# Softmax normalisation moved from the probabilities to the finished head pairs

## The diff under test

The multiplication on POOL is dropped: the probabilities go into the transposes unnormalised. VectorE writes the inverted sums of a pair's four units into `inverse` (4 columns for each of the two heads) and, after the fourth, turns it in blocks of 32x32. The sync engine stores the eight rows in DRAM by four transfers and, by two more, spreads each head's row of 512 over 64 partitions of `norm`. Four steps after that fourth inversion VectorE multiplies the finished PSUM bank by `norm` into a raw tile in SBUF; ScalarE rounds this tile and POOL (for the last pair VectorE) makes the rest. In `mix2` POOL now also rounds the latent and rope tiles. Each reciprocal is now followed by a wait of VectorE on itself (`ch.link`).

```diff
@@ -1277,7 +1286,7 @@
                         mm.then_inc(scores_ready, 1)
                 if 0 <= s - BEHIND < n:
                     u, g = units[s - BEHIND], c.units + s - BEHIND
-                    pe.wait_ge(probs_scaled, g + 1)
+                    pe.wait_ge(probs_ready, g + 1)
                     if u["rows"]:
                         if g:
                             pe.wait_ge(copied_a, g)
@@ -1315,7 +1324,7 @@
                     pe.wait_ge(copied_b, g + 1)
                     hd = c.heads + u["head"]
                     if u["n"] == 0 and hd >= 2:
-                        pe.wait_ge(head_split, hd - 1)
+                        pe.wait_ge(head_normed, hd - 1)
                     if s - BEHIND - 1 in ready:
                         pe.wait_ge(*ready[s - BEHIND - 1])
                     many = u["keys"] // P
@@ -1342,8 +1351,6 @@
                     u, g = units[s], c.units + s
                     r = red[:, g % 4, :]
                     dve.wait_ge(scores_ready, g + 1)
-                    if g >= 4:
-                        dve.wait_ge(probs_scaled, g - 3)
                     ch.link(dve.reduce_max(r[:, 0:2], scores[g % 2][:, :, 0:u["keys"]], mybir.AxisListType.X))
                     if u["nsink"] is not None:
                         ch.link(dve.scalar_tensor_tensor(out=r[:, 2:4], in0=r[:, 0:2], scalar=-u["scale"], in1=u["nsink"],
@@ -1360,7 +1367,14 @@
                     dve.wait_ge(probs_ready, g + 1)
                     if u["nsink"] is not None:
                         ch.link(dve.tensor_tensor(r[:, 4:6], r[:, 4:6], r[:, 6:8], ALU.add))
-                    dve.reciprocal(r[:, 8:10], r[:, 4:6]).then_inc(sums_inverted, 1)
+                    hd = c.heads + u["head"]
+                    if u["n"] == 0 and hd >= 2:
+                        dve.wait_ge(inverse_stored[hd % 2], 64 * (hd // 2))
+                    if hd < 2:
+                        dve.wait_ge(pool_made, 3)
+                    ch.link(dve.reciprocal(inverse[:, hd % 2, 0:8].rearrange("p (a n) -> p a n", n=4)[:, :, u["n"]], r[:, 4:6]))
+                    if u["n"] == 3:
+                        dve.transpose(inverse_t[:, hd % 2, :], inverse[:, hd % 2, :]).then_inc(sums_turned, 1)
                 if 0 <= s - BEHIND < n:
                     u, g = units[s - BEHIND], c.units + s - BEHIND
                     dve.wait_ge(turned_b, g + 1)
@@ -1370,13 +1384,17 @@
                 e = s - BEHIND - 2
                 if 0 <= e < n and units[e]["n"] == 3:
                     u, hd = units[e], c.heads + units[e]["head"]
-                    dve.wait_ge(head_rounded, hd + 1)
-                    dve.tensor_tensor(u["lo"], bank[HEADS[hd % 2]][:], u["hi"].bitcast(F32), ALU.subtract)\
-                       .then_inc(head_split, 1)
+                    dve.wait_ge(attended, c.units + e + 1)
+                    dve.wait_ge(inverse_spread[hd % 2], 32 * (hd // 2 + 1))
+                    dve.tensor_tensor(u["raw"], bank[HEADS[hd % 2]][:], u["norm"], ALU.mult).then_inc(head_normed, 1)
+                    if e == n - 1:
+                        dve.wait_ge(head_split, hd)
+                        dve.wait_ge(head_rounded, hd + 1)
+                        dve.tensor_tensor(u["lo"], u["raw"], u["hi"].bitcast(F32), ALU.subtract).then_inc(head_split, 1)
 
         def attend_act(act, c, units, turned, extra=()):
             n = len(units)
-            for s in range(n + BEHIND + 2):
+            for s in range(n + BEHIND + 3):
                 if 0 <= s - BEHIND < n:
                     u, g = units[s - BEHIND], c.units + s - BEHIND
                     act.wait_ge(turned_a, g + 1)
@@ -1399,22 +1417,44 @@
                     ins.then_inc(probs_ready, 1)
                 if s in extra:
                     extra[s]()
-                e = s - BEHIND - 1
+                e = s - BEHIND - 2
                 if 0 <= e < n and units[e]["n"] == 3:
-                    u, g, hd = units[e], c.units + e, c.heads + units[e]["head"]
-                    act.wait_ge(attended, g + 1)
-                    act.activation(u["hi"], bank[HEADS[hd % 2]][:], ACT.Copy).then_inc(head_rounded, 1)
+                    u, hd = units[e], c.heads + units[e]["head"]
+                    act.wait_ge(head_normed, hd + 1)
+                    act.activation(u["hi"], u["raw"], ACT.Copy).then_inc(head_rounded, 1)
 
         def attend_pool(pool, c, units, extra=()):
 
-            for s, u in enumerate(units):
-                g = c.units + s
+            for s in range(len(units) + BEHIND + 1):
                 if s in extra:
                     extra[s]()
-                pool.wait_ge(sums_inverted, g + 1)
-                p = pbuf[:, g % 4, :, 0:u["keys"]]
-                pool.tensor_tensor(p, p, red[:, g % 4, 8:10].unsqueeze(2).broadcast_to([P, 2, u["keys"]]), ALU.mult)\
-                    .then_inc(probs_scaled, 1)
+                e = s - BEHIND - 2
+                if 0 <= e < len(units) - 1 and units[e]["n"] == 3:
+                    u, hd = units[e], c.heads + units[e]["head"]
+                    pool.wait_ge(head_rounded, hd + 1)
+                    pool.tensor_tensor(u["lo"], u["raw"], u["hi"].bitcast(F32), ALU.subtract).then_inc(head_split, 1)
+
+        def attend_sp(sp, c, units):
+
+            for u in units:
+                if u["n"] != 3:
+                    continue
+                hd = c.heads + u["head"]
+                h, nth = hd % 2, hd // 2 + 1
+                sp.wait_ge(sums_turned, hd + 1)
+                if nth > 1:
+                    sp.wait_ge(inverse_spread[h], 32 * (nth - 1))
+                for b in range(4):
+                    sp.dma_start(inverse_rows[h, :, 32 * b:32 * (b + 1)], inverse_t[32 * b:32 * b + 8, h, :])\
+                      .then_inc(inverse_stored[h], 16)
+                sp.wait_ge(inverse_stored[h], 64 * nth)
+                if hd:
+                    sp.wait_ge(head_normed, hd - u["apart"])
+                if u["ropes"]:
+                    sp.wait_ge(rope_split, len(ROPES) * (c.at("tables") + 1))
+                for side in range(2):
+                    sp.dma_start(u["norm"][side * HD:(side + 1) * HD, :], inverse_rows[h].rearrange("(a n) q -> a (n q)", a=2)[side:side + 1, :].to_broadcast([HD, S]))\
+                      .then_inc(inverse_spread[h], 16)
 
         def attend_end(c, units):
             c.units += len(units)
@@ even_sp
+                if j == 12 + RING:
+                    attend_sp(sp, c, even_units())
@@ mix2_sp
-            stream_sp(sp, g + 2, t["b_gates"][i], 3 * KD)
+            stream_sp(sp, g + 2, t["b_gates"][i], 3 * KD, RING, lambda: attend_sp(sp, c, grouped_units() + latent_units()))
@@ units: even, grouped, latent (two further keys)
+   even and grouped: ropes=0, norm=norm_a[:], apart=0
+   latent: norm=b_qr[:, 1, :] if j % 2 else norm_a[:], apart=min(j, 1)  (ropes is there already)
@@ the gate tile in mix2_pe
-                    pe.wait_ge(head_split, c.heads + len(units) // 4 - 1)
+                    pe.wait_ge(head_normed, c.heads + len(units) // 4 - 1)
@@ mix2_act
-            def round_latent(j):
-                src, _, at, to = LATENTS[j]
-                act.activation(to, src[:, at, :], ACT.Copy).then_inc(latent_rounded, 1)
-            extra = {at: (lambda j=j: round_latent(j)) for j, at in enumerate(LATENT_AT)}
-
-            def round_rope(j):
-                act.activation(rope_hi[:, j, :], ROPES[j], ACT.Copy).then_inc(rope_rounded, 1)
-            extra.update({at: (lambda j=j: round_rope(j)) for j, at in enumerate(ROPE_AT)})
-            extra[0] = lambda at=g: round_ahead(act, at)
+            extra = {0: lambda at=g: round_ahead(act, at)}
@@ mix2_pool
@@ -2549,12 +2584,19 @@
 
             def split_latent(j):
                 src, lo, at, hi = LATENTS[j]
+                if j == 0:
+                    pool.wait_ge(acc_drained, drained(c.tiles + len(TILES2) - 1))
+                    pool.wait_ge(rotated, c.at("rotated") + len(ROTS2))
+                if j == 4:
+                    pool.wait_ge(scores_ready, c.units + 16)
+                pool.tensor_copy(hi, src[:, at, :]).then_inc(latent_rounded, 1)
                 pool.wait_ge(latent_rounded, len(LATENTS) * L + j + 1)
                 pool.tensor_tensor(lo[:, at, :], src[:, at, :], hi.bitcast(F32), ALU.subtract).then_inc(latent_split, 1)
             extra = {at + 2: (lambda j=j: split_latent(j)) for j, at in enumerate(LATENT_AT)}
             extra.update({at: (lambda i=at + 1: split_grouped(i)) for at in range(3)})
 
             def split_rope(j):
+                pool.tensor_copy(rope_hi[:, j, :], ROPES[j]).then_inc(rope_rounded, 1)
                 pool.wait_ge(rope_rounded, len(ROPES) * L + j + 1)
                 pool.tensor_tensor(rope_lo[:, j, :], ROPES[j], rope_hi[:, j, :].bitcast(F32), ALU.subtract).then_inc(rope_split, 1)
             extra.update({at + 2: (lambda j=j: split_rope(j)) for j, at in enumerate(ROPE_AT)})
```

(24 more changed lines are left out.)

## The program it belongs to

```python
s = jnp.where(valid, einsum('bnqhgd,bnkhd->bnhgqk', qb, kw) * scale, -inf)
m = jnp.maximum(jnp.max(s, -1, keepdims=True), sk)
p = jnp.exp(s - m)
denom = jnp.sum(p, -1, keepdims=True) + jnp.exp(sk - m)
o = jnp.einsum('bnhgqk,bnkhd->bnqhgd', (p / denom), vw)
# second block, for grouped (ya) and for latent heads (yb, queries and keys with a rope part)
p = jax.nn.softmax(sc, axis=-1)
o = jnp.einsum('bhgqk,bkhd->bqhgd', p, v)
```

## Baseline

| what | us |
|---|---|
| median of 3 executions | 3390.3 (3389.56 to 3391.41) |
| the profiled execution, its time | 3391.45 |
| its span | 3389.6 |
| busy: TensorE, VectorE, ScalarE, POOL | 3334.5, 2094.2, 1541.7, 2007.8 |
| POOL scaling of probabilities (L1416), 88 times | 151.3 |
| attention units: even, first `mix2`, second `mix2` | about 430 to 490, 2043 to 2150, 2755 to 2866 |
| median landing of a 64 KB transfer from SBUF to SBUF | 2.6 |

### Profiler output for the unedited kernel

One profiled execution on the slowest core, in us unless ns is written; L12 is line 12 of the kernel. 1 busy time (PEld: TensorE's weight loads), 2 busy tenths in 40 slices (PEclk: granted clock), 3 DMA queues, 4 the chain that ended last, 5 costly groups with the idle time before them and its releaser, 6 DMA issues.

```text
span 3389.6 us, 47920 instructions
## 1 busy us (share of the span) xinstructions
PE 3334.5 (98%) x18368; PEld 2740.6 (81%) x18368; DVE 2094.2 (62%) x2991; ACT 1541.7 (45%) x2418; POOL 2007.8 (59%) x2336
## 2 busy tenths in 40 slices
PE   9999999999999999999999999999999999999999
PEld 8888868888888888758888886788788877888887
DVE  5556776644764477876645678326766685238667
ACT  4334554333533355575333547434444566334444
POOL 6555655555655557754665558555655676546664
PEclk9999999999999999999999999999999999999999
DMA  5223303233232412202332220123222210332321
GB/s 175 81 86 120 104 26 120 80 112 112 81 106 87 136 61 94 84 2 85 125 112 100 81 87 23 61 90 125 100 100 87 92 60 14 98 114 88 111 100 62
DMA packets 89267, 303.42 MB, mean 90 GB/s; under 512 B 10448, under 2 KB 15056, under 8 KB 88656
## 3 DMA queue, kind: packets, MB, share of 16 engines
q1 hardware_dynamic: 86928, 298.27, 26.0%
q10 hardware_dynamic: 2112, 2.10, 0.2%
HBM read 296.13 MB, written 2.10 MB: 88 GB/s over the span
## 4 chain that ended last, share of the span: by engine, by line
PE 44%; DVE 10%; issue 2%; POOL 1%; ACT 1%; DMA 0%; DVEq 0%; ACTq 0%; POOLq 0%
PE bank L426 8%; PE bank L427 8%; PE bank L428 8%; PE bank L983 3%; PE bank L985 3%; PE bank L984 3%; PE bank L1324 1%; DVE red L1347 1%; PE scores L1270 1%; PE bank L2437 1%; PE bank L1289 1%; PE bank L2438 1%; PE bank L2439 1%; POOL extra_lo L415 1%; DVE sqsum L584 1%
## 5 line engine op out<-in xcount | busy, mean ns | idle before, releaser
L415 POOL TENSOR_TENSOR w_lo<-w_raw,w_hi 128x256 fp32r<-128x256 f32 x1754 | 1380.2, 822 | 1048.8 <-ACT w_hi L388 798.4
L426 PE MATMUL bank<-xh,w_hi 128*128 128x512 f32 x2544 | 994.2, 391 | 4.1 <-issue 1.5
L428 PE MATMUL bank<-xh,w_lo 128*128 128x512 f32 x2544 | 988.6, 389 | 0.0
L427 PE MATMUL bank<-xl,w_hi 128*128 128x512 f32 x2544 | 988.4, 389 | 0.0
L388 ACT ACTIVATE w_hi<-w_raw 128x1024 fp32r<-128x1024 f32 (+2 forms) x485 | 498.9, 1039 | 672.4 <-DMA w_raw<-in_ffn_up 272.1
L426 PEld LDWEIGHTS bank<-xh,w_hi 128*128 128x128 f32 x2544 | 477.8, 188 | 103.8 <-issue 3.2
L428 PEld LDWEIGHTS bank<-xh,w_lo 128*128 128x128 f32 x2544 | 477.6, 188 | 99.8
L427 PEld LDWEIGHTS bank<-xl,w_hi 128*128 128x128 f32 x2544 | 477.9, 188 | 96.7 <-issue 0.5
L1106 DVE TENSOR_TENSOR y_tok<-y_tok,bank 128x512 f32<-128x512 f32 x232 | 157.5, 685 | 224.0 <-PE bank L985 224.0
L415 POOL TENSOR_TENSOR extra_lo<-extra_raw,w_hi 128x256 fp32r<-128x256 f32 x208 | 187.1, 932 | 138.9 <-ACT w_hi L388 119.4
L1140 DVE TENSOR_TENSOR work<-bank,sqsum 128x512 f32<-128x512 f32 x88 | 60.7, 690 | 268.1 <-PE bank L428 268.1
(11 more groups left out here) (460 smaller groups left out, 6170.9 us busy)
## 6 DMA issues: line engine op xcount, KB each, us to landing
w_raw<-in_ffn_up SPq DMA_DIRECT2D x176, 512.0 KB, 3.5
w_raw<-in_b_ffn_up SPq DMA_DIRECT2D x64, 512.0 KB, 3.6
extra_raw<-in_ffn_down SPq DMA_DIRECT2D x52, 512.0 KB, 4.5
w_raw<-in_b_gates SPq DMA_DIRECT2D x48, 512.0 KB, 3.5
extra_raw<-in_b_ffn_down SPq DMA_DIRECT2D x40, 512.0 KB, 4.6
w_raw<-in_od_in SPq DMA_DIRECT2D x33, 512.0 KB, 3.6
w_raw<-in_b_in SPq DMA_DIRECT2D x24, 512.0 KB, 3.8
w_raw<-in_ffn_down SPq DMA_DIRECT2D x20, 512.0 KB, 3.5
```

Source lines behind the costliest of these rows:

```text
L415: ins = pool.tensor_tensor(lo_of(g, part), raw_of(g, part), hi_of(g, part).bitcast(F32), ALU.subtract)
L426: pe.matmul(out, wh, hi, start=first, stop=False)
L427: pe.matmul(out, wh, lo, start=False, stop=False)
L428: return pe.matmul(out, wl, hi, start=False, stop=last)
```

## Expected

TensorE was taken as nearly the limit in attention, with POOL and VectorE holding the grouped loop. Each of two mix2 mixers wins 4 us and loses 1.5, so 2.5 each, 5 us won: 3385 us, range 3374 to 3394.

## Timing with the edit

New time over old: 1.0035, so close to no change.

| kernel | median us | runs | ratio to before, 95% interval |
|---|---|---|---|
| before | 3390.73 (3389.56 to 3393.19) | 6 | |
| changed | 3404.41 (3401.56 to 3405.28) | 6 | 1.0035 (1.0025 to 1.0046) |

A forecast was written before the change was run, and what follows sets the result against it.

The forecast's parts named there:

- 4 us won per mixer, since the loop is freed and VectorE is less disturbed: In each mix2 mixer, grouped and latent units together, taking the scaling off POOL was to win 4 us.
- where nothing was in its way: In mix2 attention, a two-element multiply was taken as 0.24 us undisturbed, making 16 of them about 3.5 us too long.
- POOL and VectorE hold the grouped loop; at most 15 us can be won: In mix2's grouped units both engines hold the loop; TensorE's idle time caps the gain at some 15 us over two mixers.
- Waiting on each reciprocal costs 0.1 us, the turns 0.6 us per mixer, half of it on the path, 1.5 us per mixer: On VectorE in mix2, 0.1 us for each of 32 units plus 0.6 for turns, half on the path: 1.5 us lost.
- I give the even mixer nothing: In the even mixer TensorE hardly idles, so no gain was counted there.
- The multiply replaces the subtraction at equal cost: On VectorE, the multiply by the spread sums takes the old subtraction's place at about equal cost.
- VectorE shouldn't wait for the transfers: Store and spread need some 5 us in sequence and have four steps of about 2.5 to 3 us, so no wait.
- The way to a slower kernel that I named: Transfers outlast the four steps, VectorE and TensorE stand perhaps 1 us for each of 22 pairs: about 3402 us; slower: 0.14.
- The last pair's longer ending is covered: At the end of attention, gate matmuls cover the last pair's longer ending, so it costs nothing.

## Looking back

### Why the prediction was wrong

The forecast was 3385 us, 5 us won. The measured outcome is 3404.4 us, 13.7 us lost. **The main cause is that POOL's new subtraction for each finished pair of heads (its rest), and at the start of mix2 the rests of grouped and latent tiles, run at a moment when VectorE next needs a small operation out of SBUF, which then stands still until POOL ends.** With POOL's instructions started only after a reciprocal of VectorE, all work kept, the kernel took 3390.5 us, level with before, and none of the 88 small operations lasted over 0.85 us. The second cause is VectorE's longer chain: without the turn, the transfers and the waits on reciprocals the changed kernel took 3394.7 us. With both removed it took 3384.6, 8.1 us under before. On this way through the four kernels the sum reads 8.1 us won, 6.8 lost to the chain and 15.0 lost to the holds, where the forecast had 8 won, 3 lost and nothing for the holds.

- "4 us won per mixer, since the loop is freed and VectorE is less disturbed": this step failed. The gain of 8 us is there only where POOL's instructions hold nothing. I saw the disturbance (a two-element multiply of 0.67 us that ended with POOL's instruction) and counted it by POOL's busy time, so that less work meant less disturbance, and wrote only that rests and roundings would "still disturb some", without a price. Yet the two-element multiplies of the first mix2 mixer took 7.7 us after 7.3. The old scaling of 1.9 us was released by a reciprocal and lay over VectorE's next copy (0.67 us) and row maximum (1.22 us), which read PSUM and were not held; only its end stuck out, and the small operations behind it mostly lasted 0.24 to 0.67 us instead of 0.16. The new rest of a finished pair is released by ScalarE's rounding, about 2 us after the reciprocal, and runs 1.27 us into the next small operation. Of the 88 small operations 18 lasted over 0.85 us, where 6 had before; 14 of the 18 ended with such a rest. These stalls cost 15.0 us as the kernel stands and 11.0 without the longer chain.
- The reading that a two-element multiply takes 0.24 us "where nothing was in its way" was wrong as well: that one ended with a scaling too. The undisturbed length is 0.16 us, so the 16 multiplies had 4.7 us of excess before and not 3.5.
- "POOL and VectorE hold the grouped loop; at most 15 us can be won": nothing measured speaks against it. The kernel before with the roundings added to POOL lost 13.3 us, part of it by longer holds of VectorE, and the most that any kernel won was 8.1 us.
- "Waiting on each reciprocal costs 0.1 us, the turns 0.6 us per mixer, half of it on the path, 1.5 us per mixer": half of that sum is 1.9 us and not 1.5. The wait was sized right (the copy behind it starts 0.12 us later), the turns were sized low (0.14 us each, 1.1 us for the eight of a mixer). Together the chain is 13.7 us longer over the three attentions; 6.8 us of it counted where the stalls are absent, which is the half that was assumed, and 10.8 as the kernel stands, against 3 forecast. The even mixer's share had been left out.
- "I give the even mixer nothing": its 24 units lost 3.05 us, 0.75 for each of the four pairs whose rest fell on a small operation.
- "The multiply replaces the subtraction at equal cost": right for the multiply (0.68 us for both), but the subtraction did not vanish. It moved to POOL, where it takes 1.27 us, and in 14 cases it held a small operation of VectorE by 0.7 to 1.0 us.
- "VectorE shouldn't wait for the transfers": right. The spread landed in 2.9 us (median), and no multiply waited for a transfer. The way to a slower kernel that I named, late transfers at about 3402 us, was not the one that occurred; that its time lies near the measured one is chance. (Its own sum is off, too: 22 us less the 5 or 8 us of gain is 3404 to 3407.)
- "The last pair's longer ending is covered": nothing speaks against it. The lag did not grow between the last unit of the first mix2 mixer (11.6 us) and the first unit of the second (11.1).

The Trainium skill states, in "SBUF — State Buffer", section "Who interferes with whom", that a VectorE instruction with two SBUF inputs contends with a GpSimd instruction (POOL here) that reads SBUF, that one in a 2-port mode, which tensor_scalar can enter, contends too, and that whichever issues first has the shared port pair for the whole instruction. The traces agree: the held instructions have two SBUF inputs (1.12 and 1.3 us against 0.16) or are tensor_scalar (0.88 against 0.17). By the same section an instruction with one SBUF input outside the 2-port modes does not contend; the reciprocals of the attention units agree with it: they took 0.15 to 0.17 us throughout, and in the kernel before 40 of the 88 overlapped an instruction of POOL, most of them only in part. The row maxima out of PSUM, too, took the same 1.21 to 1.23 us (1024 columns) under a POOL instruction or without one.

Open: about 3 us of the profiled difference lie between the even units and the first mix2 unit. About 0.6 us came in at the even tail, where TensorE idled 1.29 us until POOL had ended a rest at 497.46 us, and 2.4 us in the odd mixer, whose code is unchanged (last section). How large that part is in the timed runs isn't shown.

### What to carry to other kernels

An engine off the critical path costs by when it starts as well as by how long it works. Before taking work off POOL or handing it to it, look at what releases each of its SBUF instructions and at what VectorE does in the microsecond after: over VectorE's reads of PSUM it cost nothing here, over a small operation with two SBUF inputs or a tensor_scalar it delayed the whole chain by up to the length of POOL's instruction. Tying POOL's start to the event after which VectorE turns to PSUM was worth 15 us here and needed one semaphore. And a wait of an engine on its own short instruction is not free: 66 of them put the next instruction back by 0.12 us each, and without them the kernel took 7.5 us less.

### What the runs showed of the hardware

TensorE's granted clock fell in places that have nothing to do with the change. In the odd mixer TensorE idles 1.6 to 1.7 us and then runs 20 filler matmuls. They took 2.50 us in the profiles of before, of the kernel that ties POOL's start to a reciprocal, and of the one without turn, transfers and waits. In the other five profiles they took 3.96 to 4.13 us. The windows over them (stretch, length, busy us of PE, PEld, DVE, ACT, POOL, granted clock, DMA share, GB/s), of the changed kernel:

```profile
1443.50:1447.50 4.00, 4.00 (x27) 3.80 (x28) 0.00 (x0) 1.76 (x4) 3.63 (x3) 0.66 0.00 0
```

and of the kernel before:

```profile
1440.00:1444.00 4.00, 4.00 (x48) 3.23 (x44) 0.00 (x0) 2.23 (x6) 3.71 (x4) 1.00 0.00 0
```

The fastest kernel of all, with both costs removed, had the slow fillers, so they don't explain the outcome; they are worth 1.5 to 1.6 us of a single profile. Why the clock fell in some and not in others stays open: TensorE's idle time just before was 1.65 to 1.68 us in the three quick ones and 1.60 to 1.72 in the five others. It is a reason not to read differences of 2 us from one profile; whether it is part of why one kernel's runs spread over 4 us isn't shown.

In the first mix2 mixer the changed kernel had such a fall right behind a stall. TensorE had idled 2.07 us for VectorE's copy, and then came at about half clock (same columns, TensorE alone):

```profile
2063.00:2064.00 1.00, 1.00 (x18) 0.50 0.00 0
2064.00:2065.00 1.00, 1.00 (x11) 0.50 0.09 16
```

Half of full speed is the 1.2 GHz level of 2.4. The 16 transposes and 16 value matmuls behind it took 1.12 and 1.97 us against 0.71 and 1.09 at full clock, so this stall of VectorE cost 1.3 us beyond its own length. At the same place in the second mixer the idle time was 1.37 us and the clock stayed full; the lag there grew by 3.5 us, in the first mixer by 5.6. Where the waits were kept only ahead of the turns, the idle time at this place was 1.26 us and the clock stayed full as well.
